# Another order of the steps within an attention block of a two-layer decoder

### Which function is being tuned?

```python
def _layer(x, c, pos, attend, conv_prev, p):
    mod = jnp.dot(jax.nn.silu(c), p['w_ada']) + p['b_ada']
    sh_a, sc_a, g_a, sh_f, sc_f, g_f = [m[:, None, :] for m in jnp.split(mod, 6, axis=-1)]
    h = _rmsnorm(x, p['g_attn']) * (1 + sc_a) + sh_a
    q, k, v, zu, zv = jnp.split(h @ p['w_in'], IN_SPLITS, axis=-1)
    q = _rope(_rmsnorm(q.reshape(b, t, N_HEADS, HEAD_DIM), p['g_q']), pos)
    k = _rope(_rmsnorm(k.reshape(b, t, N_KV_HEADS, HEAD_DIM), p['g_k']), pos)
    a_out = attend(q, k, v, p['sinks'])        # window of 128: the block before and this one
    u = jax.nn.gelu(zu)
    vg = _layernorm(jax.nn.gelu(zv).reshape(b, t, GMLP_GROUPS, GMLP_GW), p['ln_g'], p['ln_b'])
    s_out = _spatial_gate(u, vg, p['w_s'], p['b_s'])     # u * (causal w_s @ vg + b_s), chunks of 128
    x = x + g_a * (jnp.concatenate([a_out, s_out], axis=-1) @ p['w_out'])
    h = _rmsnorm(x, p['g_ffn']) * (1 + sc_f) + sh_f
    hu = h @ p['w_ffn_in']
...
    x = x + g_f * ((jax.nn.silu(gate) * up) @ p['w_ffn_out'])
```

### What was edited?

The steps of a block change places; none is added or left out. The projection of the block after next (`qkv`) moves between the two score steps, ahead of the output projections. The output projections (`wo`) move ahead of `pv`, one of the two quarters in a tile's second block ahead of `tqk`, the other behind it; the residual adds go behind `mask` 1 and `qn`. `ss`, `qn` and `rope` come before `pv`. For a tile's second block, `to`, `mix` and `z` are done in the next block, behind that block's `sc` 0 and the next `qkv`. At the end of the list `fn` moves behind `tqk`.

```diff
--- before.py
+++ after.py
@@ -118,70 +118,67 @@
     for B in blks[0:2]:
         steps += [("qkv", B, 0), ("ss", B, 0), ("qn", B, 0), ("rope", B, 0)]
     steps += stats(tiles[0]) + [("xh", B, 0) for B in tiles[0].full] + [("tqk", blks[0], 0)]
-    unmixed = None
+    unmixed = ungated = None
     for i, B in enumerate(blks):
         T, attn = B.T, not B.kv_only
         first, last = B is T.blks[0], B is T.blks[-1]
         before, after, after2 = tile(T.idx - 1), tile(T.idx + 1), tile(T.idx + 2)
         proj = blks[i + 2] if i + 2 < len(blks) else None
         pairs = [] if before is None else ([0, 1, 2, 3] if len(T.blks) == 1 else [2 * B.b, 2 * B.b + 1])
-        h1, h2 = pairs[:len(pairs) // 2], pairs[len(pairs) // 2:]
         tail = len(blks) - 1 - i
         f = tail if tail < 2 else None
         q = 1 - tail
         xs = [[(k, after2, j) for k in ("xr", "h")] if after2 else [] for j in range(4)]
         if tail == 2:
             steps += [("kv", None, 0)]
-        long = first and not last
         if first and T.idx > 0:
             steps += [("xh", X, 0) for X in T.full[1:]]
         steps += [("fq", None, q)] if f is not None else []
-        steps += [("sc", B, 0)] if attn else []
+        steps += [("sc", B, 0), ("mask", B, 0)] if attn else []
         steps += [("mix", unmixed, 0)] if unmixed else []
-        unmixed = None
-        steps += [("wo", before, p) for p in h1]
-        steps += [("fn", None, q)] if f is not None else []
+        steps += [("qkv", proj, 0)] if proj else []
+        steps += [("to", ungated, 0), ("mix", ungated, 0), ("z", ungated, 0)] if ungated else []
+        unmixed = ungated = None
         if last and after:
-            steps += [("lnr", after, 0)]
-        steps += [("mask", B, 0), ("sc", B, 1)] if attn else []
-        steps += [("xadd", before, p) for p in h1]
-        if last and after:
-            steps += [("xh", after.full[0], 0)]
+            steps += [("lnr", after, 0), ("xh", after.full[0], 0)]
+        steps += [("sc", B, 1)] if attn else []
+        steps += [("ss", proj, 0)] if proj else []
+        if i == 0:
+            steps += [("wst", l, 0), ("bias", l, 0), ("bias", l, 1)]
         if last:
-            steps += xs[2]
+            steps += [("wo", before, p) for p in pairs[:1]] + xs[2]
+        if l == 0 or i > 1:
+            steps += ada(2 if l == 0 and i < 11 else 1, B)
+        steps += [("mask", B, 1)] if attn else []
+        steps += [("qn", proj, 0), ("rope", proj, 0)] if proj else []
+        steps += [("tqk", blks[i + 1], 0)] if i + 1 < len(blks) else []
         if first and after2:
             steps += [("sq", after2, 0)]
-        if i == 0:
-            steps += [("wst", l, 0), ("bias", l, 0), ("bias", l, 1)]
-        if long:
-            steps += [("wo", before, p) for p in h2]
-        steps += [("qkv", proj, 0)] if proj else []
-        if l == 0 or i > 1:
-            steps += ada(2 if l == 0 and i < 11 else 1, B)
-        steps += [("tqk", blks[i + 1], 0)] if i + 1 < len(blks) else []
-        steps += [("mask", B, 1), ("pv", B, 0)] if attn else []
-        if long:
-            steps += [("xadd", before, p) for p in h2]
+        if last:
+            steps += [("xadd", before, p) for p in pairs[:1]]
+            steps += [("fn", None, q)] if f is not None else []
+            for p in pairs[1:]:
+                steps += [("wo", before, p), ("xadd", before, p)]
+        else:
+            steps += [("fn", None, q)] if f is not None else []
+            steps += [("wo", before, p) for p in pairs] + [("xadd", before, p) for p in pairs]
+        steps += [("pv", B, 0)] if attn else []
+        if last:
+            steps += xs[3]
         if first and after2:
             steps += [("nrm", after2, 0)]
-        if last:
-            steps += xs[3]
-        steps += [("ss", proj, 0)] if proj else []
         steps += [("on", B, 0)] if attn else []
-        if not long:
-            steps += [("wo", before, p) for p in h2]
-        steps += [("qn", proj, 0), ("rope", proj, 0)] if proj else []
         if first and after:
             g, st = gelus(after), [("lnst", X, 0) for X in after.full]
             steps += g[0:1] + xs[0] + g[1:2] + st[0:1] + xs[1] + g[2:] + st[1:]
-        steps += [("to", B, 0), ("z", B, 0)] if attn else []
-        if long and attn:
+        if attn and first and not last:
+            steps += [("to", B, 0), ("z", B, 0)]
             unmixed = B
+        elif attn and tail > 0:
+            ungated = B
         elif attn:
-            steps += [("mix", B, 0)]
+            steps += [("to", B, 0), ("z", B, 0), ("mix", B, 0)]
         steps += [("fs", None, q)] if f is not None else []
-        if not long:
-            steps += [("xadd", before, p) for p in h2]
     assert not pairs_left
     for p in range(4):
         steps += [("wo", tiles[-1], p), ("xadd", tiles[-1], p)]
```

### What does the profiler show before the change?

The page is one execution under the profiler, slowest core; times in us unless marked ns, Lnnn a source line. Parts: engine busy times, 40 slices in busy tenths (PEclk is TensorE's granted clock), DMA queues, the critical chain, the costliest instruction groups (busy, mean ns, idle before and its releaser), DMA issues.

```text
span 1785.4 us, 32635 instructions; the slowest of 8 cores (1776.0 to 1785.4 us)
## 1 busy us (share of the span) xinstructions
PE 1591.5 (89%) x11572; PEld 1008.8 (57%) x11572; DVE 1121.0 (63%) x2227; ACT 991.0 (56%) x1792; POOL 702.6 (39%) x951
## 2 busy tenths in 40 slices
PE   1378999859999999999996899987799999999998
PEld 1246666545555555555553566654566665656665
DVE  0236566648983698468922566674699369847972
ACT  1357677555673467247722767755466446726750
POOL 2145656533440344025412566654154134403430
PEclk9779999979999999999998999998899999999999
DMA  9993342254755475538396122106296669647836
GB/s 161 203 227 66 71 71 43 20 82 83 131 101 92 66 131 103 92 53 139 66 165 109 24 42 44 25 2 94 42 153 107 105 115 154 109 82 140 143 70 130
DMA packets 66381, 172.23 MB, mean 96 GB/s; under 512 B 12960, under 2 KB 31904, under 8 KB 65712
## 3 DMA queue, kind: packets, MB, share of 16 engines
q0 software_dynamic: 48224, 142.86, 49.4%
q1 hardware_dynamic: 18000, 27.29, 5.6%
HBM read 301.47 MB, written 11.49 MB: 175 GB/s over the span
## 4 chain that ended last, share of the span: by engine, by line
PE 80%; DVE 6%; DMA 5%; ACT 4%; issue 3%; another core or an unknown queue 1%; POOL 1%; DVEq 0%; ACTq 0%; SPq 0%; POOLq 0%
PE ps_ring L456 27%; PE ps_qkv L456 19%; PE ps_pv L697 17%; PE ps_scores L456 12%; DMA sb_XT<-xT 2%; ACT sb_OV L802 1%; DMA sb_OV<-w_ffn_out 1%; DMA sb_OV<-w_ada 1%; DMA sb_OV<-w_ffn_in 1%; PE ps_pv L609 1%; PE ps_pv L456 1%; DVE sb_OV L1016 1%; PE ps_scores L592 1%; DVE sb_OV L1097 1%
## 5 line engine op out<-in xcount | busy, mean ns | idle before, releaser
L456 PE MATMUL ps_ring<-sb_OV 128*128 128x256 bf16 (+5 forms) x3624 | 540.5, 307 | 46.1 <-DVE sb_XT L1061 17.1
L1291 POOL TENSOR_TENSOR sb_OV<-sb_OV 128x368 bf16<-128x368 f32 (+2 forms) x264 | 260.3, 987 | 543.8 <-ACT sb_OV L909 543.0
L456 PEld LDWEIGHTS ps_ring<-sb_OV 128*128 128x128 bf16 x3624 | 349.9, 101 | 214.6 <-issue 69.0
L456 PE MATMUL ps_qkv<-sb_OV 128*128 128x370 bf16 (+4 forms) x2016 | 356.4, 331 | 12.6 <-DMA sb_OV<-w_in 7.0
L697 PE MATMUL ps_pv<-sb_OV 128*128 128x368 bf16 (+2 forms) x2112 | 347.9, 327 | 15.8 <-DMA sb_OV<-w_ffn_out 8.1
L697 PEld LDWEIGHTS ps_pv<-sb_OV 128*128 128x128 bf16 x2112 | 208.0, 99 | 153.0 <-issue 23.7
L456 PEld LDWEIGHTS ps_qkv<-sb_OV 128*128 128x128 bf16 x2016 | 198.0, 99 | 152.9 <-issue 28.9
L456 PE MATMUL ps_scores<-sb_OV 128*128 128x370 bf16 (+2 forms) x1408 | 241.5, 324 | 0.0
L456 PEld LDWEIGHTS ps_scores<-sb_OV 128*128 128x128 bf16 x1408 | 137.4, 98 | 89.9 <-issue 0.2
L904 ACT ACTIVATE sb_OV<-ps_scores,sb_small 128x368 f32<-128x368 f32 (+2 forms) x176 | 117.1, 666 | 110.0 <-PE ps_scores L456 110.0
L904 ACT ACTIVATE sb_OV<-ps_ring,sb_small 128x368 f32<-128x368 f32 (+2 forms) x176 | 117.0, 666 | 103.0 <-PE ps_ring L456 103.0
(11 more groups left out here) (131 smaller groups left out, 1685.1 us busy)
## 6 DMA issues: line engine op xcount, KB each, us to landing
sb_OV<-w_ffn_in POOLq DMA_DIRECT2D x132, 512.0 KB, 6.6
sb_OV<-w_ffn_out POOLq DMA_DIRECT2D x48, 704.0 KB, 9.9
sb_OV<-w_ada POOLq DMA_DIRECT2D x48, 512.0 KB, 7.5
sb_XT<-xT SPq DMA_DIRECT2D x10, 1024.0 KB, 27.7
yT<-sb_XT SPq DMA_DIRECT2D x2, 2944.0 KB, 19.6
sb_OV<-w_in POOLq DMA_DIRECT2D x4, 1024.0 KB, 29.1
sb_OV<-w_out POOLq DMA_DIRECT2D x2, 2048.0 KB, 36.8
sb_OV<-w_in POOLq DMA_DIRECT2D x2, 1536.0 KB, 45.2
```

The source lines that it names most:

```text
L456: ins = e.matmul(out, a, b, start=i == 0, stop=i == len(pairs) - 1)
L1291: e.tensor_tensor(actT[:, f, o:o + B.OW], conv[0][i][:, 0:B.OW], conv[1][i][:, 0:B.OW], ALU.mult)._wait_ge(*ACT_SILU.at((A.n, v))).then_in ...
```

### What were the times without the change?

| what | value |
|---|---|
| time, median of 3 (lowest, highest) | 1785.29 us (1783.18, 1787.13) |
| profiled execution, span of the slowest core | 1785.4 us (cores 1776.0 to 1785.4) |
| TensorE matmul busy | 1591.5 us, 89% |
| VectorE, ScalarE, GpSimd busy | 63%, 56%, 39% |
| mean granted TensorE clock, that core | 0.959 |
| TensorE busy in 240 to 280 us / 360 to 400 us | 37.84 / 23.67 of 40 us |
| TensorE waits, 140 to 350 us: for the divided heads (L1028) / for the exponential (L838) / all | 3.0 us / 2.1 us / 18.3 us |
| head scaling (`qn`, VectorE L1037), mean of one, 1030 to 1180 us | 822 ns |
| V copy (ScalarE L853) / one of the two roots of `lnr` (L831) | 0.27 / 0.21 us |
| `ada` / `tqk` on TensorE at 1053 us | 0.56 / 0.44 us |
| wait for mask 1 ahead of the sampled values (L615) at 387 us | 2.54 us |

### What was predicted before the run?

TensorE was taken to bound both attention stretches. New waits less removed ones gave 13 to 27 us over some 16 tiles, plus 0 to 4 us at the ends, low end likelier: 1799 us, range 1778 to 1816.

### What happened to the run time?

| | before | changed |
|---|---|---|
| median (lowest, highest) | 1784.24 us (1782.75, 1787.13) | 1863.68 us (1860.77, 1864.58) |
| profiled execution, span of the slowest core | 1785.4 us | 1863.0 us |
| TensorE matmul busy / idle in the span | 1591.5 / 193.9 us | 1623.8 / 239.2 us |
| mean granted clock, that core | 0.959 | 0.931 |
| 14 middle tiles, 7 in each layer | 407.9 us | 475.8 us |

What follows compares the result with a forecast made beforehand.

Steps and rivals of the forecast that it cites:

- waits removed: Both attention stretches: TensorE's waits for gates, normalised heads, first exponential and last mask go, 2.3 us per tile.
- new wait for the bank: Tile's second block: second output projection waits for the first one's bank, its residual add late on VectorE; 2.5 to 3.4 us.
- new wait for the mixing copy: Tile's first block: modulation matmuls wait about 0.6 us for the mixing copy, now behind square and V copy.
- longer tile: Attention tiles: new waits less removed ones make 0.8 to 1.7 us per tile, 13 to 27 us over some 16 tiles.
- The old idle time: Kernel before, 140 to 350 us: TensorE waits 18.3 us in all, about 2.3 us per tile.
- the list of new waits: Attention tiles: bank wait in the second block and mixing-copy wait in the first, 3.1 to 4.0 us per tile together.
- matmul time held constant: Whole kernel: the matmul work is unchanged, so only waits can move.
- the other side: Tile's second block: VectorE reaches the residual add in time, wait under 1 us, 1769 us; faster was given 0.25.
- Ends of attention: Each end of attention: no output projection ahead of the FFN squares' wait, mask wait filled; 0 to 4 us more, both layers.

### Why was the prediction right on one wait and wrong on the size?

**Main cause.** The projection of the next heads was put right behind the first scores, and the residual add behind mask 1 and the head scaling. Both tie TensorE, in a tile's second block and the one after, to one in-order chain on VectorE and ScalarE: second exponential, mask, head scaling, two residual adds, last quarter of the next input. TensorE stalls twice a tile: over the kernel 39.1 us for the bank that the late add holds and 30.3 us for the projection's input, and behind the second stall most of the projection runs at half clock, 28.8 us more busy time. With the last quarter of the input moved ahead of the second output projection, and nothing else, the kernel fell from 1863.7 to 1816 us, so that hand-off and its clock carry 47 of the 79 us (43 of 78 by the ratios). With the residual add put back alone it fell to 1844.7 us. With both it took 1815 us, no better than with the first alone, because ScalarE now modulated that quarter ahead of the copy of the transposed heads (26.9 us of new waits). With that modulation put behind the copy it took 1818 us, because a third queue then came last: ScalarE's squares wait for GpSimd's rotation of the heads before, ahead of the mixing copy that TensorE needs. With the mixing copy put ahead of the squares too the kernel took 1801 us, which brings the runs to 62 of the 79 us. They were cumulative in this order only; the single gains do not add.

Term by term, against what was forecast (us per tile, over the 14 middle tiles; the sum of the 14 in brackets):

| term | forecast | measured |
|---|---|---|
| waits removed | 2.3 | 2.3 (31.5: mask 1 14.0, gate 8.3, divided heads 5.6, exponential 3.6) |
| new wait for the bank | 2.5 to 3.4 | 2.6 (36.7) |
| new wait for the mixing copy | 0.6 | 0.2 (3.1) |
| new wait of the projection for its input | none | 2.4 (33.4) |
| longer matmuls | none | 2.2 (31.1) |
| longer tile, with smaller waits of 0.3 less | 0.8 to 1.7 | 4.9 (67.9) |

**Right: slower, by a bank wait in a tile's second block.** The prediction read from the code that the second output projection needs the bank whose residual add now stands behind mask and scaling, and summed the chain from mean durations to a wait of 2.5 to 3.4 us. (Its own terms, a chain of 5.2 to 6.3 us less 2.9 us of work, give 2.3 to 3.4.) The trace shows 2.2 to 2.8 us in most tiles, 3.6 and 3.9 us in two, and 39.1 us in 16 waits. The chain was shorter than forecast: in the block shown the add ended 4.6 us after the scores, with the squares begun during them and mask 1 at 0.68 us.

**Right: what the order removes.** The removed waits came out at the forecast 2.3 us a tile; over the whole kernel the waits for the gate fell from 12.0 to 3.2 us, those for mask 1 from 18.2 to 4.5 us and those for the divided heads from 11.0 to 7.0 us. The old idle time was read a little low: the 18.3 us between 140 and 350 us fall on seven tiles of 30.1 us, 2.6 us a tile and not 2.3.

**Wrong: the list of new waits ended there.** The step that failed is "new waits of 3.1 to 4.0 us against 2.3 removed". It followed the banks and left out the other thing that the moved step waits for, its own input. The projection of the block after next reads all four quarters of the modulated input. The last quarter is prepared behind the values of the block before; in the old order three quarters of an output projection, the transposes, the spatial matmuls and both pairs of scores lay between, 7.8 us on TensorE (1056.74 to 1064.51 us), in the new one only one pair of score matmuls (0.39 us). The missed wait is 30.3 us in all, and 5.4 us more in two waits where the tile holds the sampled tokens and VectorE prepares their part: 2.4 us a tile, nearly as large as the one forecast.

**Wrong: matmul time held constant.** "The matmul work is unchanged, so only waits can move" counted instructions and not their clock. In the changed kernel a projection behind the wait for its input took 4.16 to 5.28 us against 2.77 without one (in one tile 2.76), and the granted clock went from 1.00 to 0.87 over the 13 us that hold most of it. Of the two levels, 2.4 and 1.2 GHz, the projection at 297.43 us began on the upper and was granted the lower from 298.61 us on; the one at 330.26 us, of 5.28 us, ran on the lower throughout (0.50). The Trainium skill, "TensorE: Matmul & The Clock Gate", section "HAM oscillation — how this bites in real kernels", says that waits between short groups of matmuls let the clock be throttled again, so that the next group starts cold. This trace agrees for the projection at 330.26 us, and differs for the one at 297.43 us, which started at full clock and lost it on the way. The longer matmuls came to 32.3 us of 77.6, a term that the sum did not have.

**Wrong: the other side.** "VectorE reaches the residual add in time", with mask 1 at 0.7 us, was priced at a wait under 1 us. Mask 1 did take 0.68 us in the block shown and TensorE still waited 2.18 us.

**Ends of attention.** 0 to 4 us more were forecast; layer 0 took 2.2 us less and layer 1 0.9 us more, 1.3 us less in sum.

**Range.** 1816 us as the upper end was 48 us too low. With the input wait (30 us) and the slower projections (29 us) added to the forecast 1799 the sum would have been about 1858 us.

### What carries over to other kernels?

When a step is moved ahead on the critical engine, list every wait that it has, inputs as well as banks, and for each one the chain that feeds it on every other in-order queue, with the work that used to lie between. A step moved ahead also drags its followers ahead in the other queues: ScalarE reached the squares early, sat there for GpSimd, and held up a copy that had been ready. Price a stall that repeats each tile at the half clock behind it too: in the tile shown a stall of 2.3 us cost 3.7 us, with the 1.4 us (4.16 less 2.77) behind it, and up to 2.5 us were lost behind it in others (5.28 less 2.77).

### What was not expected of the hardware, and what stays open?

How much of the cost of a stall lay in the clock behind it. After stalls of 2.18 and 2.32 us the 16 projection matmuls took 4.16 us against 2.77. Two stalls are not needed: with the residual add put back, stalls of 0.52 and 3.33 us were followed by a projection of 5.28 us. With residual add and input both early, stalls of 0.52 and 1.73 us were still followed by 4.44 us; with the modulation moved behind the head copy they were 0.52 and 1.03 us, and the projection took 2.76 us. With the bank stall alone (2.39 us, only the input early) the output projection behind it took 2.54 and not 1.91 us, and the next projection was back on the upper level by 262.03 us, 0.2 us after its first recorded matmul. Which stalls bring the clock down, and by how much, was read from these tiles and not varied by itself. With the modulation behind the head copy this clock and the 26.9 us of the scores' waits were saved, and the kernel still took as long: time won ahead of a slower chain was only waited away behind it.

Mask 1 on VectorE, the same 128x1024 multiplication, took 0.68 us in the block shown and 1.55 us in a block of the run with the modulation behind the head copy, with GpSimd at work beside it both times; in the block with 0.68 us GpSimd's four operations took 2.77 us, and 1.74 us where VectorE had no mask to multiply. The Trainium skill, "SBUF — State Buffer", section "SBUF: two separate sides", says that these two engines share a port pair under an exclusive lock, so that a VectorE instruction with two inputs in SBUF and a GpSimd instruction that reads SBUF wait for each other's whole instruction. The durations agree with that, on either side in turn; no run separated the two engines, so it is argued and not shown.

Some 16 us over the kernel before remain at 1801 us, with the mixing copy ahead of the squares; 9.6 of them are in the middle tiles. The waits of that kernel as a whole are the projection's input (16.1 us), the loads of the modulation weights (14.7 against 4.1 us before) and mask 1 (13.9 against 18.2 us before), besides those at the start and the ends. Whether the early projection can be made free, or would have to go back, wasn't tried.
